# Hybrid decoder step on eight cores: the opening transfers ordered by need and held back, six raw weight buffers, x in 4 KB runs

## The chip, the cores and the metric

The kernel runs on all 8 cores of one Trainium2 chip, as one launch. The metric is the device time of one execution in microseconds, which is that of the slowest core.

## What is computed

One layer of a hybrid decoder for a prompt of 2048 positions and eight short samples. Every position is normalised, projected by `w_in`, passed through three mixers (dilated attention, RG-LRU, HGRN2) and projected by `w_out`:

```
h = rmsnorm(x, norm_g)                 # x: 2048 x 1024, f32
z = h @ w_in                           # columns: qa ka va ga xb gb qc fc ic gc
o_a = combine(dilated_branch(qa, ka, va, w, r) for (w, r) in DILATED) * silu(ga)
o_b = rg_lru(causal_conv(xb), ...) * silu(gb)
o_c = norm(hgrn2(silu(qc), 1 - g, ic, log(g))) * silu(gc)
y = rmsnorm(x + concat(o_a, o_b, o_c) @ w_out, final_norm_g)
```

The states (keys, values, convolution, LRU and HGRN2) are outputs too.

## The kernel before, in words

Each core owns 256 prompt positions and one sample of 8. What lies ahead of its own positions it computes itself: the 2048 positions that end with its own are cut into seven groups of 256 (`GROUPS`) and the own group of 264 (`NO`). Each group is read as two *halves* of 128 positions (the very last half has 136), numbered x0, x1, x2 and so on: x0 and x1 belong to group 0, x2 and x3 to group 1.

A product of f32 precision is made of three matmuls on TensorE, hi by hi, hi by lo and lo by hi. So each half of x and each tile of weights goes through a chain first.

- A half of x (512 KB): SyncE loads it (L544). ScalarE squares it (step X1, L801), VectorE sums over the eight 128-row blocks (L1043), TensorE adds over the partitions with a matmul with ones (XS, L1406), ScalarE takes Ln and Exp (X2, L809 and L811), VectorE multiplies block by block (L1051, eight instructions), ScalarE rounds to `h_hi` (X3, L818), and GpSimd subtracts to get `h_lo` (L734; for x1 alone VectorE, L1058).
- A weight tile (512 KB, w0, w1, ...): SyncE loads it into one of four raw buffers `w_big` (L522), ScalarE rounds two halves of it to `w_hi` (step W, L835), VectorE subtracts to get `w_lo` (L1063).

A *product* (P0, P1, ...; L1352 to L1354) is 24 matmuls: one k tile of 128 columns over a group's 256 positions, or all 384 v columns for 128 positions. In the first pass a group (a *visit*) has three k products, which need both halves of the group and one weight tile each (w0, w1, w2), and then two v products, which need w3, w4 and w5 together. So group 0 is P0 to P4, group 1 P5 to P9, group 2 P10 to P14. After seven groups comes the own group with all gates, then a second pass over the groups (LRU, with attention blocks between) and a third (HGRN2), then `w_out`, residual, final norm and the store of y.

The order is written out by hand. `plan()` makes one list `steps`; each engine's function walks that list and issues its part of each step, so the order within an engine is that of the list and no engine overtakes itself. `post[i]` holds what is to be issued behind product Pi: the evacuation of Pi (`out`), the next weight tiles, and the x chain of the next group (X1 twice behind a group's first product, XS and X2 of its first half behind the second product, XS, X2 and both X3 behind the third). ScalarE does all squares, Ln, Exp, roundings and evacuations in this order.

SyncE issues every DMA, in the same order and with the waits in its own instruction stream, so a wait there holds all DMAs behind it. At the start (step `const`, L579 to L589) it issues x0, the parameters, x1, w0 to w3, x2 and four constants without any wait. There are three raw x buffers (`x["r"] = s % 3`): half s + 3 is loaded in step X3 of half s (L615), once GpSimd has finished with the buffer. The same step of a group's second half stores `h_hi` and `h_lo` of the group (1 MB each, L620 and L621) to DRAM for the later passes. There are two buffers of `h_hi` and `h_lo` for groups; ScalarE writes group g + 2 into the buffer of group g once the stores of g have landed (L817). With four raw weight buffers w4 waits for w0 to be split, w5 for w1.

x lies in DRAM as [1024, positions]: a half is 8 pieces of 512 bytes for each partition. The output y is stored as [1024, 264] in three DMAs (L697), in pieces of 1056 bytes.

```
 613     elif k == "X3":
             i, x = s[1], xs[s[1]]
             load_x(i + 3)
             if i % 2 and x["g"] < NG:
                 ...
                 sp.wait_ge(S["h_lo"], i + 1)
                 dma(d_hi[g], flat(h_hi[r])).then_inc(S[f"h_store{r}"], 16)
                 dma(d_lo[g], flat(h_lo[r])).then_inc(S[f"h_store{r}"], 16)
```

Of the kernel before, what the change touches and what calls it, by code (L numbers as in the profile page):

```python
# [1679 lines left out]
```

## Time and profile before

| what | value |
|---|---|
| median of 3 runs | 758.15 us (755.2, 758.15, 791.34) |
| the profiled execution | 757.42 us |
| its span (slowest core, core 5) | 755.9 us |
| spans of the 8 cores | 746.8 to 755.9 us |
| PE (matmul) busy | 696.3 us, 92% of the span |
| DVE, ACT, POOL busy | 452.0, 368.5, 182.5 us |

The profile is of one execution on its slowest core. PE is TensorE, DVE VectorE, ACT ScalarE, POOL GpSimd, SP SyncE; SPq rows are DMA issues. PEclk is the clock that TensorE was granted, as a share of full speed. A row of a timeline gives the start, the duration, the engine, the line, the operation with output and input, and in brackets the idle time of that engine before it and what ended it.

### The profile page before, as it was taken

The page shows a single profiled execution, that of the slowest core. Times are in us where ns is not written, and L with a number is a line of the kernel's source. Part 1 is how long each engine was busy: PE and PEld are TensorE (multiplying, and loading weights), DVE is VectorE, ACT ScalarE, POOL GpSimd, SP SyncE. Part 2 cuts the span into 40 slices and gives each one's busy share as a digit, 9 for nine tenths or more (in the row PEclk, how much of TensorE's full clock was granted, in tenths as well). Part 3 has the DMA queues.
Part 4 walks back from the last instruction along what each step waited for, and adds up shares of the span by engine and source line. Part 5 has one row for each costly group of instructions (what it writes and reads, how often), then busy time and mean ns, then how long its engine had stood idle before and what let it go on. Part 6 is the DMA issues. An engine that isn't in the chain of part 4 may idle for free.

```text
span 755.9 us, 16823 instructions; the slowest of 8 cores (746.8 to 755.9 us)
## 1 busy us (share of the span) xinstructions
PE 696.3 (92%) x5240; PEld 649.9 (86%) x5240; DVE 452.0 (60%) x1016; ACT 368.5 (49%) x803; POOL 182.5 (24%) x214
## 2 busy tenths in 40 slices
PE   0579999999998999999999999889999999999995
PEld 0579999998888899888888888679999999998994
DVE  4545555572644354457457457867767777679734
ACT  3333333333525245655654665854545545457532
POOL 0122222220000210001001001244434335358430
PEclk9999999999999899999999999999999999999998
DMA  7866665645775833414131310337120321202202
GB/s 222 218 194 196 193 196 190 231 119 158 221 213 177 277 94 144 138 35 140 45 129 39 133 39 23 123 154 252 72 112 23 134 88 48 113 23 84 86 1 79
DMA packets 54421, 97.44 MB, mean 129 GB/s; under 512 B 15464, under 2 KB 42368, under 8 KB 49200
## 3 DMA queue, kind: packets, MB, share of 16 engines
q1 hardware_dynamic: 54336, 96.37, 40.3%
q8 instruction: 46, 0.75, 0.4%
q14 instruction: 39, 0.32, 0.1%
HBM read 73.47 MB, written 23.28 MB: 128 GB/s over the span
## 4 chain that ended last, share of the span: by engine, by line
PE 71%; DVE 11%; DMA 6%; ACT 4%; issue 4%; POOL 2%; SPq 1%; DVEq 0%; ACTq 0%; POOLq 0%
PE z L1352 18%; PE z L1354 16%; PE z L1353 16%; DVE x_raw L1051 5%; PE g L1382 3%; DMA w_big<-w 3%; PE g L1412 3%; POOL h_lo L734 2%; PE sc L1439 2%; PE sc L1494 2%; PE o L1516 2%; PE g L1506 1%; PE sc L1423 1%; DMA x_raw<-x 1%; ACT h_hi L818 1%
## 5 line engine op out<-in xcount | busy, mean ns | idle before, releaser
L1352 PE MATMUL z<-h_hi,w_hi 128*128 128x256 f32 (+1 forms) x942 | 280.1, 297 | 14.7 <-DVE h_lo L1058 8.1
L1353 PE MATMUL z<-h_lo,w_hi 128*128 128x256 f32 (+1 forms) x942 | 270.5, 287 | 0.0
L1354 PE MATMUL z<-h_hi,w_lo 128*128 128x256 f32 (+1 forms) x942 | 270.1, 287 | 0.0
L1352 PEld LDWEIGHTS z<-h_hi,w_hi 128*128 128x128 f32 x942 | 183.5, 195 | 23.7 <-issue 20.4
L1353 PEld LDWEIGHTS z<-h_lo,w_hi 128*128 128x128 f32 x942 | 183.6, 195 | 0.2
L1354 PEld LDWEIGHTS z<-h_hi,w_lo 128*128 128x128 f32 x942 | 183.3, 195 | 0.0
L1352 PE MATMUL z<-w_hi,h_hi 128*128 128x384 f32 (+1 forms) x272 | 95.7, 352 | 3.9 <-ACT kfar L852 3.9
L1354 PE MATMUL z<-w_hi,h_lo 128*128 128x384 f32 (+1 forms) x272 | 92.5, 340 | 0.0
L1353 PE MATMUL z<-w_lo,h_hi 128*128 128x384 f32 (+1 forms) x272 | 92.2, 339 | 0.0
L734 POOL TENSOR_TENSOR h_lo<-x_raw,h_hi 128x1024 fp32r<-128x1024 f32 (+1 forms) x15 | 37.9, 2527 | 125.4 <-ACT h_hi L818 125.4
L745 POOL TENSOR_TENSOR l_i<-l_i,l_sq 128x256 f32<-128x256 f32 (+1 forms) x24 | 18.6, 794 | 189.3 <-DVE l_sq L1243 189.3
L758 POOL TENSOR_TENSOR f_e<-f_e,f_l 128x256 f32<-128x256 f32 (+1 forms) x48 | 38.5, 802 | 91.5 <-ACT f_e L889 91.5
L1352 PEld LDWEIGHTS z<-w_hi,h_hi 128*128 128x128 f32 (+1 forms) x272 | 50.1, 184 | 7.6 <-issue 6.4
L1051 DVE SCALAR_TENSOR_TENSOR x_raw<-x_raw,par_sb,x_rs 128x128 f32<-128x128 f32 (+1 forms) x128 | 48.0, 448 | 8.7 <-ACT x_rs L811 8.7
L1353 PEld LDWEIGHTS z<-w_lo,h_hi 128*128 128x128 f32 (+1 forms) x272 | 50.3, 185 | 2.0 <-issue 0.7
L1354 PEld LDWEIGHTS z<-w_hi,h_lo 128*128 128x128 f32 (+1 forms) x272 | 50.1, 184 | 1.8 <-issue 0.8
L886 ACT ACTIVATE f_e<-z 128x256 f32<-128x256 f32 (+1 forms) x48 | 18.3, 381 | 66.4 <-PE z L1354 59.5
L1063 DVE TENSOR_TENSOR w_lo<-w_big,w_hi 128x512 fp32r<-128x512 f32 x48 | 30.5, 686 | 27.4 <-ACT w_hi L835 26.9
L1223 DVE TENSOR_SCALAR l_xc<-l_pad,par_sb 128x256 f32<-128x256 f32 x24 | 9.9, 413 | 56.8 <-ACT l_misc L873 56.5
L1101 DVE TENSOR_TENSOR_SCAN f_cum<-ones,f_e 128x256 f32<-128x256 f32 x42 | 38.3, 912 | 8.7 <-POOL f_e L758 8.7
L1043 DVE TENSOR_REDUCE x_sum<-x_sq 128x128 f32<-128x1024 f32 (+1 forms) x8 | 16.0, 1999 | 40.8 <-ACT x_sq L801 40.8
L1225 DVE SCALAR_TENSOR_TENSOR l_xc<-l_pad,par_sb,l_xc 128x256 f32<-128x256 f32 x72 | 34.9, 484 | 8.5 <-DVE l_xc L1223 0.5
(268 smaller groups left out, 1214.9 us busy)
## 6 DMA issues: line engine op xcount, KB each, us to landing
h_hi<-d_hi SPq DMA_DIRECT2D x13, 1024.0 KB, 5.1
h_lo<-d_lo SPq DMA_DIRECT2D x13, 1024.0 KB, 7.8
w_big<-w SPq DMA_DIRECT2D x24, 512.0 KB, 6.5
x_raw<-x SPq DMA_DIRECT2D x15, 512.0 KB, 5.1
d_hi<-h_hi SPq DMA_DIRECT2D x7, 1024.0 KB, 6.9
d_lo<-h_lo SPq DMA_DIRECT2D x7, 1024.0 KB, 9.9
wo_raw<-wo SPq DMA_DIRECT2D x9, 512.0 KB, 3.9
d_v<-v_st SPq DMA_DIRECT2D x16, 192.0 KB
```

Source lines behind the costliest of these rows:

```text
L734: V.tensor_tensor(h_lo[x["slot"]][:, :, cols], x_view(x_raw[x["r"]], x["n"]), h_hi[x["slot"]][:, :, cols], ALU.subtract).then_inc(S["h_lo" ...
L745: V.tensor_tensor(l_i[u % LB][:, 0:n], l_i[u % LB][:, 0:n], l_sq[u % LB][:, 0:n], ALU.mult).then_inc(S["l_in"], 1)
L758: V.tensor_tensor(lg, lg, l1, ALU.subtract).then_inc(S["f_lg"], 1)
L1051: ins = STT(out=raw[:, c, :], in0=raw[:, c, :], scalar=pc(PN, c), in1=x_rs[i % 2][:, 0:n], op0=ALU.mult, op1=ALU.mult)
L1063: TT(lo, raw, hi, ALU.subtract).then_inc(S["w_lo_dve"], 1)
L1101: V.tensor_tensor_scan(cum[:, 0:n], keep, f_e[u % 2][:, 0:n], 0.0, ALU.mult, ALU.add).then_inc(S["f_cum"], 1)
L1225: ins = STT(out=dst, in0=src[:, j:j + n], scalar=tap, in1=dst, op0=ALU.mult, op1=ALU.add)
L1352: mm(dst, a_hi, b_hi, start=start, stop=False)
L1353: mm(dst, a_hi, b_lo, start=False, stop=False)
L1354: return mm(dst, a_lo, b_hi, start=False, stop=stop)
L1382: ins = mm(g[:w, t0:t0 + w], left[:, t0:t0 + w], right[:, t0:t0 + w], start=True, stop=True)
L1412: mm(bank(s + (x,))[:, 0:e["n"]], wbd[:, x, e["c"], :], l_xc[e["u"] % LB][:, 0:e["n"]], start=True, stop=True).then_inc(S["g_done"], 1)
```

## The change

- The opening transfers (`const`): x0 and x1 first, then the parameters and w0, without a wait. Then each load is held until an earlier one has landed: w1 until x0, w2 until x1, w3 until w0, w4 until w1, w5 until w2, x2 until w2, x3 until w3, x4 until w4.
- Six raw weight buffers for the start: w4 and w5 go to `w_first`, which lies over memory that is used later (`s_kv`), so they no longer wait for w0 and w1 to be split. w6 to w9 are loaded from the third group on (`WL`), and so are the four constants (`consts`).
- Five raw x buffers instead of three (the two new ones lie over `mix`); half s + 5 is loaded in step X3 of half s.
- The stores of h leave step X3: for group g they are a step `D` of their own, behind the fourth product of groups 0 and 1, and for later groups two products ahead of the group's first one.
- The host lays x out half by half as [128 partitions, 8 blocks x 128 positions], so that a half is one run of 4 KB for each partition; the residual input and y are laid out in long runs too.
- The sum over the eight blocks becomes three additions of halves (512, 256, 128 columns) instead of one reduction.
- `h_lo` of x0 moves from GpSimd to VectorE. ScalarE gets a small Square ahead of everything, which loads its table.

```diff
-RAWS = 4
+RAWS, RAWS0 = 4, 6
+XR = 5
...
-        x["r"] = s % 3
+        x["r"] = s % XR
...
+    for v in range(own_visit):
+        post[first_of[v] + 3 if v < 2 else first_of[v] - 2].append(("D", visits[v][1]))
+    post[first_of[2] + 1].append(("consts",))
+    for i in range(RAWS0, RAWS0 + RAWS):
+        post[first_of[2] + i - RAWS0 + 2].append(("WL", i))
...
+    w_first = nc.alloc_sbuf_tensor_at("w_first", [P, RAWS0 - RAWS, D], F32, offset=end)
...
-            dma(x_view(x_raw[r], n), i_x.rearrange("(k p) t -> p k t", p=P)[:, :, x["t0"]:x["t0"] + n]).then_inc(S[f"x_in{r}"], 16)
+            dma(x_raw[r][:, 0:KD * n], i_x[:, KD * x["t0"]:KD * (x["t0"] + n)]).then_inc(S[f"x_in{r}"], 16)
...
                 load_x(0)
+                load_x(1)
                 dma(par[:], i_par).then_inc(S["par_in"], 16)
-                load_x(1)
-                for i in range(RAWS):
+                load_w(0)
+                sp.wait_ge(S["x_in0"], 16)
+                load_w(1)
+                sp.wait_ge(S["x_in1"], 16)
+                load_w(2)
+                for i in range(3, RAWS0):
+                    sp.wait_ge(S[raw_in(i - 3)[0]], 16)
                     load_w(i)
-                load_x(2)
+                for i in range(3):
+                    sp.wait_ge(S[raw_in(i + 2)[0]], 16)
+                    load_x(i + 2)
+            elif k == "consts":
                 dma(ident[:], i_ident).then_inc(S["const_in"], 16)
...
             elif k == "X3":
-                i, x = s[1], xs[s[1]]
-                load_x(i + 3)
-                if i % 2 and x["g"] < NG:
-
-                    g, r = x["g"], x["slot"]
-                    sp.wait_ge(S["h_lo"], i + 1)
-                    dma(d_hi[g], flat(h_hi[r])).then_inc(S[f"h_store{r}"], 16)
-                    dma(d_lo[g], flat(h_lo[r])).then_inc(S[f"h_store{r}"], 16)
+                load_x(s[1] + XR)
+            elif k == "D":
+
+                g = s[1]
+                i, r = 2 * g + 1, xs[2 * g]["slot"]
+                sp.wait_ge(S["h_lo"], i + 1)
+                dma(d_hi[g], flat(h_hi[r])).then_inc(S[f"h_store{r}"], 16)
+                dma(d_lo[g], flat(h_lo[r])).then_inc(S[f"h_store{r}"], 16)
...
-                    dma(o_y[m0 * P:m1 * P, :].rearrange("(m p) t -> p m t", p=P), y_x[:, m0:m1, :]).then_inc(S["y_store"], 16)
+                    dma(o_y[:, m0 * NO:m1 * NO], y_x[:, m0:m1, :].rearrange("p m t -> p (m t)")).then_inc(S["y_store"], 16)
...
-                V.reduce_sum(x_sum[i % 2][:, 0:n], x_view(w_raws[1 - i % 2], n).rearrange("p k t -> p t k"), AX).then_inc(S["x_sum"], 1)
+                sq = w_raws[1 - i % 2]
+                link(TT(sq[:, 0:4 * n], sq[:, 0:4 * n], sq[:, 4 * n:8 * n], ALU.add))
+                link(TT(sq[:, 0:2 * n], sq[:, 0:2 * n], sq[:, 2 * n:4 * n], ALU.add))
+                TT(x_sum[i % 2][:, 0:n], sq[:, 0:n], sq[:, n:2 * n], ALU.add).then_inc(S["x_sum"], 1)
...
-            elif s == ("X3", 1):
-                x = xs[1]
+            elif k == "X3" and s[1] < 2:
+                x = xs[s[1]]
                 cols = slice(x["off"], x["off"] + x["n"])
-                dve.wait_ge(S["h_hi"], 2)
-                dve.wait_ge(S["h_lo"], 1)
+                dve.wait_ge(S["h_hi"], s[1] + 1)
```

SyncE's first DMAs before, with what each waits for. x_raw_52, 53 and 61 are the three raw x buffers; h_hi_46 and h_lo_49 hold the even groups, h_hi_47 and h_lo_50 the odd ones:

```order
L544 DMA x_raw_52<-x 128x8x128
L581 DMA par_sb<-par 128x69
L544 DMA x_raw_53<-x 128x8x128
L522 DMA w_big<-w 128x1024 x4
L544 DMA x_raw_61<-x 128x8x128
L522 DMA w_big<-w 128x1024 [waits w_lo_dve]
L544 DMA x_raw_52<-x 128x8x128 [waits h_lo]
L544 DMA x_raw_53<-x 128x8x128 [waits h_lo]
L620 DMA d_hi<-h_hi_46 128x2048 [waits h_lo]
L621 DMA d_lo<-h_lo_49 128x2048
L522 DMA w_big<-w 128x1024 [waits w_lo_dve] x5
```

The same place in the changed kernel (buffers 52, 53, 61, 62, 63):

```order
L558 DMA x_raw_52<-x 128x1024
L558 DMA x_raw_53<-x 128x1024
L596 DMA par_sb<-par 128x69
L536 DMA w_big<-w 128x1024
L536 DMA w_big<-w 128x1024 [waits x_in0]
L536 DMA w_big<-w 128x1024 [waits x_in1]
L536 DMA w_big<-w 128x1024 [waits w_in0]
L536 DMA w_first<-w 128x1024 [waits w_in1]
L536 DMA w_first<-w 128x1024 [waits w_in2]
L558 DMA x_raw_61<-x 128x1024 [waits w_in2]
L558 DMA x_raw_62<-x 128x1024 [waits w_in3]
L558 DMA x_raw_63<-x 128x1024 [waits wf_in0]
```

w5 (the first of the last five `w_big` rows before, now the second `w_first`) stood behind x3, x4 and both stores of group 0; now it stands ahead of x2.

Further on SyncE's order in the changed kernel, from the load of x5 to the stores of group 2 (v_st_73 and 74 are the staging buffers of the v products):

```order
L558 DMA x_raw_52<-x 128x1024 [waits h_lo]
L558 DMA x_raw_53<-x 128x1024 [waits h_lo]
L558 DMA x_raw_61<-x 128x1024 [waits h_lo]
L558 DMA x_raw_62<-x 128x1024 [waits h_lo]
L653 DMA d_v<-v_st_73 128x384 [waits v_out]
L645 DMA d_hi<-h_hi_46 128x2048 [waits h_lo]
L646 DMA d_lo<-h_lo_49 128x2048
L653 DMA d_v<-v_st_74 128x384 [waits v_out]
L558 DMA x_raw_63<-x 128x1024 [waits h_lo]
L558 DMA x_raw_52<-x 128x1024 [waits h_lo]
```

The stores of group 0 stand behind the loads of x7 and x8, whose waits are for `h_lo` of x2 and x3, that is of group 1.

VectorE's first rows before (x_sum_55 and 56 and x_rs_57 and 58 belong to even and odd halves):

```order
L1043 TENSOR_REDUCE x_sum_55<-x_sq 128x128
L1043 TENSOR_REDUCE x_sum_56<-w_raw 128x128
L1051 SCALAR_TENSOR_TENSOR x_raw_52<-x_raw_52,par_sb,x_rs_57 128x128 x8
L1051 SCALAR_TENSOR_TENSOR x_raw_53<-x_raw_53,par_sb,x_rs_58 128x128 x8
L1063 TENSOR_TENSOR w_lo<-w_big,w_hi 128x512 x2
L1058 TENSOR_TENSOR h_lo_49<-x_raw_53,h_hi_46 128x8x128
L1063 TENSOR_TENSOR w_lo<-w_big,w_hi 128x512 x8
```

and in the changed kernel:

```order
L1076 TENSOR_TENSOR x_sq<-x_sq 128x512
L1077 TENSOR_TENSOR x_sq<-x_sq 128x256
L1078 TENSOR_TENSOR x_sum_55<-x_sq 128x128
L1076 TENSOR_TENSOR w_raw<-w_raw 128x512
L1077 TENSOR_TENSOR w_raw<-w_raw 128x256
L1078 TENSOR_TENSOR x_sum_56<-w_raw 128x128
L1086 SCALAR_TENSOR_TENSOR x_raw_52<-x_raw_52,par_sb,x_rs_57 128x128 x8
L1086 SCALAR_TENSOR_TENSOR x_raw_53<-x_raw_53,par_sb,x_rs_58 128x128 x8
L1097 TENSOR_TENSOR w_lo<-w_big,w_hi 128x512 x2
L1092 TENSOR_TENSOR h_lo_49<-x_raw_52,h_hi_46 128x8x128
L1092 TENSOR_TENSOR h_lo_49<-x_raw_53,h_hi_46 128x8x128
```

Each reduction became three additions, and both subtractions of group 0 stand on VectorE behind the split of w0. TensorE's order is the same in both kernels.

## Rows read from the trace of the kernel before

**Rows 1.** Spans and mean granted clock, the slowest core.

```profile
core 5: 755.9 us, clock 0.978
```

**Rows 2.** Stretches: busy us (count) of PE, PEld, DVE, ACT, POOL, PEclk, DMA share, GB/s.

```profile
0.00:23.45 23.45, 1.53 (x5) 1.03 (x5) 10.55 (x22) 9.87 (x15) 4.11 (x9) 1.00 0.75 214
23.45:30.88 7.43, 7.42 (x48) 7.22 (x48) 4.04 (x7) 2.78 (x6) 0.00 (x0) 1.00 0.92 264
...
33.96:38.86 4.90, 4.90 (x28) 4.71 (x28) 1.45 (x1) 0.00 (x0) 0.00 (x0) 0.69 0.95 237
...
42.78:52.74 9.96, 9.96 (x48) 9.96 (x49) 4.11 (x16) 3.17 (x5) 5.42 (x2) 0.83 0.48 127
52.74:71.13 18.39, 17.55 (x125) 17.23 (x124) 10.54 (x18) 7.75 (x15) 4.79 (x2) 1.00 0.64 198
```

**Rows 3.** Waits of PE over the span: total us, times, longest.

```profile
PE g L1406 <- DVE x_sum L1043: 16.9, 3, 11.5
...
PE z L1352 <- POOL h_lo L734: 6.5, 6, 1.1
```

**Rows 4.** Timeline of ACT, 0 to 45 us.

```profile
6.92 1.28 ACT L801 ACT_TABLE_LOAD   x1 [6.92 <-DMA x_raw<-x]
...
11.31 1.06 ACT L801 ACTIVATE w_raw<-x_raw 128x1024 f32<-128x1024 f32 x1 [2.04 <-DMA x_raw<-x]
...
28.10 0.39 ACT L852 ACTIVATE kfar<-z 128x256 f32<-128x256 f32 x1 [6.30 <-PE z L1354]
...
40.40 1.15 ACT L835 ACTIVATE w_hi<-w_big 128x512 fp32r<-128x512 f32 x2 [7.67 <-DMA w_big<-w]
```

**Rows 5.** Timeline of DVE, 12 to 25 us.

```profile
12.46 1.90 DVE L1043 TENSOR_REDUCE x_sum<-w_raw 128x128 f32<-128x1024 f32 x1 [1.22 <-ACT w_raw L801]
...
14.29 4.28 DVE L1051 SCALAR_TENSOR_TENSOR x_raw<-x_raw,par_sb,x_rs 128x128 f32<-128x128 f32 x16
18.48 1.29 DVE L1063 TENSOR_TENSOR w_lo<-w_big,w_hi 128x512 fp32r<-128x512 f32 x2
22.08 1.23 DVE L1058 TENSOR_TENSOR h_lo<-x_raw,h_hi 128x1024 fp32r<-128x1024 f32 x1 [2.31 <-POOL h_lo L734]
```

**Rows 6.** DMA by stretch: us, PEclk, mean share of the DMA engines, GB/s.

```profile
11.30:20.00 8.70, 1.00 0.92 307
51.00:53.00 2.00, 1.00 0.94 224
57.00:62.00 5.00, 1.00 1.00 393
```

**Rows 7.** DMA issues of the whole span, median us from issue to landing.

```profile
h_hi<-d_hi SPq DMA_DIRECT2D x13, 1024.0 KB, 5.1
...
wo_raw<-wo SPq DMA_DIRECT2D x9, 512.0 KB, 3.9
...
y<-y_x SPq DMA_DIRECT2D x1, 264.0 KB, 3.1
```

**Rows 8.** Timelines of ACT, DVE, POOL and PE, 61 to 72 us (group 2's chain).

```profile
61.84 0.39 ACT L852 ACTIVATE kfar<-z 128x256 f32<-128x256 f32 x1 [2.05 <-PE z L1354]
...
62.79 1.04 ACT L818 ACTIVATE h_hi<-x_raw 128x1024 fp32r<-128x1024 f32 x1
...
62.99 4.34 DVE L1051 SCALAR_TENSOR_TENSOR x_raw<-x_raw,par_sb,x_rs 128x128 f32<-128x128 f32 x8 [0.90 <-ACT x_rs L811]
...
63.98 2.41 POOL L734 TENSOR_TENSOR h_lo<-x_raw,h_hi 128x1024 fp32r<-128x1024 f32 x1 [12.47 <-ACT h_hi L818]
...
71.37 0.35 PE L1352 MATMUL z<-h_hi,w_hi 128*128 128x256 f32 x1 [1.07 <-POOL h_lo L734]
```

**Rows 9.** Timeline of SP's queue: the first issue and that of group 1's last store.

```profile
1.06 0.45 SPq L544 DMA_DIRECT2D x_raw<-x  x1
...
52.63 0.42 SPq L621 DMA_DIRECT2D d_lo<-h_lo  x1
```

**Rows 10.** DMA issues between 48 and 66 us, us from issue to landing.

```profile
d_lo<-h_lo SPq DMA_DIRECT2D x1, 1024.0 KB, 11.5
```

More of the change, by code:

```diff
@@ L63 @@
 CHUNKS = [(0, P), (P, P), (OWN, NT)]
+XPARTS = [(t, P) for t in range(0, PRE, P)] + [(PRE, NO - P), (PRE + NO - P, P)]
 PN, PF, PCW, PCB, PBA, PBX, PLAM, PH0, PCS, PGN, PLB, PFLAG, NPAR = 0, 8, 16, 28, 31, 34, 37, 40, 43, 52, 55, 61, 69
@@ L307, in build @@
     i_kc, i_vc, i_s0 = inp("kc", [4, P, NCH * KPIECE]), inp("vc", [NSK, AW]), inp("s0", [P, NH * HD])
-    o_y, o_k, o_v, o_vs = out("y", [D, NO]), out("ko", [AW, NO]), out("vo", [OWN, AW]), out("vso", [NT, AW])
+    o_y, o_k, o_v, o_vs = out("y", [P, KD * NO]), out("ko", [AW, NO]), out("vo", [OWN, AW]), out("vso", [NT, AW])
     o_small, o_st, o_ss = out("small", [P, NCH * 8]), out("st", [P, NH * HD]), out("ss", [P, NH * HD])
@@ L330, in build @@
     mix, hq = sb("mix", [P, 9, NO]), sb("hq", [P, NH, NO])
-    x_raw.append(nc.alloc_sbuf_tensor_at("x_raw2", [P, KD * XW], F32, offset=end - 4 * NH * NO))
+    x_raw += [nc.alloc_sbuf_tensor_at(f"x_raw{2 + r}", [P, KD * XW], F32, offset=end - 4 * (NH + 9) * NO + 4 * r * KD * XW) for r in range(XR - 2)]
     x_view = lambda t, n: t[:, 0:KD * n].rearrange("p (k t) -> p k t", k=KD)
@@ L387, in build @@
     w_raw_last = nc.alloc_sbuf_tensor_at("w_raw_last", [P, D], F32, offset=st_end)
-    raw_of = lambda i: w_big[:, i % RAWS, :] if i < NWA else w_raw_last[:] if i == NW - 1 else w_raws[i % 2][:, 0:D]
+    first_raw = lambda i: RAWS <= i < RAWS0
+    big_raw = lambda i: i if i < RAWS else (i - RAWS0) % RAWS
+    raw_before = lambda i: i - RAWS0 if i < RAWS0 + RAWS else i - RAWS
+    raw_of = lambda i: (w_first[:, i - RAWS, :] if first_raw(i) else w_big[:, big_raw(i), :] if i < NWA else w_raw_last[:] if i == NW - 1
+                        else w_raws[i % 2][:, 0:D])
+    raw_in = lambda i: (f"wf_in{i - RAWS}", 16) if first_raw(i) else (f"w_in{big_raw(i)}", 16 * (1 if i < RAWS else (i - RAWS0) // RAWS + 2))
     wo_raw = [nc.alloc_sbuf_tensor_at(f"wo_raw{r}", [P, D], F32, offset=x_at + 16 * AW + 4 * D * r) for r in range(2)] + [wo_last]
@@ L591, in _ @@
                 i = s[1]
-                if i + RAWS < NWA:
+                if i >= RAWS0 and i + RAWS < NWA:
                     load_w(i + RAWS)
@@ L637, in _ @@
             elif k == "s0":
+                for ended in w_ended(RAWS0 - 1):
+                    sp.wait_ge(*ended)
                 dma(s_mask[:], i_smask).then_inc(S["sm_in"], 16)
@@ L729, in _ @@
                 x = xs[s[1]]
-                if s[1] == 1:
+                if s[1] < 2:
                     continue
+                if s[1] == 2:
+                    pool.wait_ge(S["h_lo"], 2)
                 cols = slice(x["off"], x["off"] + x["n"])
@@ L788, in _ @@
             k = s[0]
-            if k == "par":
+            if k == "const":
+                act.wait_ge(S["zeroed"], 1)
+                A(dp[:, 6, :], ones[:, 0:NCH], ACT.Square)
+            elif k == "par":
                 act.wait_ge(S["par_own"], 1)
@@ L827, in _ @@
                 if i < NWA:
[L828 removed]
+                    act.wait_ge(S[raw_in(i)[0]], raw_in(i)[1])
                 elif i < NW:
@@ L1667 @@
     last = CORES - 1
-    y = [np.asarray(r[c]["y"]) for c in range(CORES)]
+    y = [np.asarray(r[c]["y"]).reshape(P, KD, NO).transpose(1, 0, 2).reshape(D, NO) for c in range(CORES)]
     k = [np.asarray(r[c]["ko"]).T for c in range(CORES)]
```

18 lines of the change are left out of this document (10 added, 8 removed).

## Prediction, made before the changed kernel ran

> **What bounds the kernel now.** I read the cores first: core 5 is the slowest and sets the time [rows 1]. Its TensorE is the bound almost everywhere, so the table by stretches is next, cut where TensorE stopped or began [rows 2]. The reader should see three holes. TensorE has 1.53 us of work until 23.45; it stands from 30.88 to 33.96 (3.08 us) and from 38.86 to 42.78 (3.92 us). Behind each hole it also runs at half clock for a while: the mean granted clock is 0.69 and 0.83 in the two stretches that follow [rows 2]. From 52.74 on it waits only about 1.1 us per group. The waits of TensorE confirm it: 16.9 us in three waits for the sums of squares (the start and the second hole), and six waits for GpSimd's `h_lo` with 6.5 us together [rows 3].
>
> What ended each hole is in the timelines. The start is one chain: x0 lands at 6.92, then ScalarE loads its table (1.28 us), x1 lands at 11.31 [rows 4], and VectorE reduces until 14.36, multiplies until 18.57, splits w0 until 19.77, stands 2.31 us until GpSimd has written `h_lo` of x0, and subtracts until 23.31 [rows 5]. The second hole is the sum of x2, queued on VectorE and ScalarE behind w3 and w4. The third is w5: ScalarE stood 7.67 us for it, until 40.40 [rows 4]. In SyncE's order before, w5 stands behind x3, x4 and the two 1 MB stores of group 0.
>
> **The start, step by step.** x0 and x1 are now first, 4 KB runs, and only the parameters and w0 are behind them. A 512 KB load of 4 KB runs landed 3.9 us after issue, a 1 MB load 5.1 [rows 7]. The first issue is at 1.06 [rows 9] and the barrier ahead of it is unchanged, so my estimate is x0 at 5.0 and x1 at 6.3. Bounds for x1: 6.2 (1 MB in 5.1 us) and 11.31 (as now); I take the lower end, since the present loads share their queue with four weight tiles issued behind them without a wait, and since runs of 512 bytes move slower: x alone moved 224 GB/s at a share of 0.94, the stores in long runs 393 at 1.00 [rows 6].
>
> The Trainium skill (DMA: Bandwidth & Descriptors, Specifications) puts the smallest transfer at line rate at 512 bytes; by that rule the longer runs of x would gain nothing. The rows on 224 and 393 GB/s disagree with it here, but they are not from the same moment, so the case stays below as a rival with 750.9 us.
>
> From x1 at 6.3: square 1.06 [rows 4], to 7.4. Three additions instead of 1.90 [rows 5]: 512 columns cost 1.29 / 2 = 0.65 [rows 5], the halves of that about 0.35 and 0.2, and two links between them some 0.1 each, 1.4 together; bounds 1.2 (no link cost) and 1.9. So 8.8. The multiplications start about 0.5 later (Ln and Exp of x0, whose sum was ready 1.4 earlier) and take 4.28, to 13.6; the split of w0 1.29, to 14.9; both subtractions on VectorE 2 x 1.23, to 17.3 [rows 5]. P0 starts 0.14 later as before: 17.45 instead of 23.45. **Gain 6.0.** The table load is covered by the wait for x0. w0 is needed at 11; as third load it lands at about 8.5.
>
> **Until the end of group 0.** P0 and P1 keep their 7.43 us [rows 2], slow clock at the start included; they need w1 and w2, which land before 12. Evacuation of P0 comes 4.65 after its start (28.10 - 23.45), the sum of x2 5.86 after that (33.96 - 28.10) [rows 2, 4]: rounding of w3 and w4, squares, reduction. All stays in ScalarE's and VectorE's order, only the reduction is 0.45 shorter. So the second hole stays: the sum at 17.45 + 4.65 + 5.41 = 27.5, P1 ends at 24.9, hole 2.6 instead of 3.08. I let the half clock stay too: 4.90 us for P2 with both sums [rows 2], to 32.4. x2 must have landed by 25: it is the ninth load; if each held load takes 6 us and three are in flight, it lands at 20 at the latest, some 5 us of margin.
>
> The third hole goes. w5 no longer waits for w1 or the stores; it lands at 16 to 20 and is split on VectorE by about 30. Behind P2 the v products follow at once, and without the hole no half clock: 9.96 at 0.83 [rows 2] is 8.3 at full, to 40.7.
>
> **What is late next.** P5 needs `h_lo` of x3. This chain starts with P2's evacuation (32.3) and its order is unchanged. One group later it took 71.37 - 61.84 = 9.53 us [rows 8]; in it VectorE's eight multiplications take 4.34 us beside GpSimd's subtraction instead of half of 4.28. So P5 starts at 32.3 + 9.5 = 41.8, a new wait of 1.1 us, the one that groups 2 to 7 have already. Before, P5 started at 52.74 [rows 2]. **Gain at P5 10.9 us**: 6.0 at the start, 0.5 in the second hole, 3.9 and 1.7 from the third, less the new 1.1 and roundings.
>
> **The stores of group 0 and 1.** They move from the first free moment to behind x7 and x8, whose waits are for `h_lo` of group 1. So SyncE issues group 0's last store at about 43.3 (41.6 for x8, then three issues of 0.4 to 0.5). Queued behind that wait are also `d_v` and all later DMAs. Who waits: ScalarE's `h_hi` of x4, due 10.05 us after P5 (62.79 - 52.74) [rows 2, 8], at 51.9. Group 1's store landed 11.5 us after its issue at 52.63, behind x loads in short runs [rows 9, 10]; here that gives 54.8, 2.9 late. This costs nearly nothing: `h_hi` of x4 finished at 63.83 and ScalarE stood until VectorE was done with x5 at 67.3 [rows 8], so some 3 us are slack, and if GpSimd starts later the multiplications run in 2.2 instead of 4.34, a gain of up to 0.9. I take 0; range -0.9 to +1.5, and the same once more for group 1's stores at x6.
>
> The last edits: the constants and w6 to w9 (2.8 MB) move to the third group, where DMA is busy 0.64 [rows 2] and nothing needs them before the own group; 0. The deeper x buffers: 0, since x is not what the 1.1 us per group wait for. The last y store, 3.1 us to landing [rows 7], in longer runs: 0.2, between 0 and 1.
>
> **Sum.** 10.9 + 0.2 = 11.1 off the profiled execution's 757.42 gives 746.3. (That execution is 0.7 below the median of 758.15; against the median it is 747.1.)
>
> **Rivals.**
> - *More than that.* The clock stays up behind the 2.6 us hole: no row shows a hole of this length in the first pass, 1.07 us does not drop it, 3.08 does [rows 2, 8]. Then P2 with its sums takes 4.90 x 0.69 = 3.4, 1.5 less. With the 0.9 twice from the later stores and y at its best, 757.42 - 11.1 - 1.5 - 1.8 - 0.6 = 742.4.
> - *x comes no earlier.* If eight cores reading at once, not the run length or the loads behind, set x1's 11.31, then sum at 13.8, multiplications to 18.2, P0 at 22.1; all later steps shift by 4.65: 750.9. For it: moving 214 GB/s at a share of 0.75 in that stretch [rows 2] is not little. Against: 307 GB/s at 11.3 to 20, all weights in 4 KB runs, with all cores reading [rows 6].
> - *The late stores stop ScalarE (slower).* Place: `h_hi` of x4 and of x6. If x8, `d_v` and group 0's stores (2.8 MB) move at only 127 GB/s, as in 42.78 to 52.74 [rows 2], they land 22 us after 42, at 64: 12 late, 9 beyond the slack. For group 1, x9, x10, `d_v` and its stores (3.35 MB) take 26 us: 16 late, 13 beyond. Then 746.3 + 22 = 768. It decides from about 5.5 us beyond the slack in each of the two groups, where the whole gain is gone. Against: the stores ran at 393 GB/s once they flowed [rows 6]; the 127 is low because the queue was idle half the time (share 0.48).
>
> **How the numbers follow.** Forecast 0.60 (own range 744 to 749, from x1 up to 1 us either way and the stores' range), more 0.20, x no earlier 0.12, stores 0.08. A measurement of this kernel tells about 2%, 15 us, from no change, so faster means below 743.0: nearly all of the second case and nothing else, 0.18. Slower by over 2% (above 773) is half of the last: 0.04. The rest, 0.78, lies within. The range reaches from the middle of the second case to past the third: 740.5 to 752.5, which leaves out the stores' case and a tail.
>
> **What would show it.** Right: no table load behind x0; x1's square at about 6.3; P0 at 17 to 18; a hole of 2 to 3 us ahead of the sum of x2; no wait for w5; a wait of about 1 us for `h_lo` ahead of P5 at 41 to 43. Wrong: x1 after 9; ScalarE standing ahead of `h_hi` of x4 or x6 with TensorE standing ahead of P10 or P15 for more than 2 us; new waits for DMA in the own group.

## The result, and the profile after

The changed kernel took 748.04 us (median of 5 runs), the kernel before 756.58 us beside it: ratio 0.988, 95% interval 0.9867 to 0.9892, so 8.2 to 10.1 us less. Forecast were 11.1 us less. One of the five runs, 761.39 us, was in a slower state, in which the cores of one die take longer at a lower granted clock; ratios are taken from the other runs alone. By the bound of 2% this is no change that a measurement of this kernel tells for certain; by the interval it is a gain of 1.2%.

Which core is the slowest changed: it was core 5 [rows 1], it is now core 2. Two of the eight cores of the changed kernel, span and granted clock:

```profile
core 2: 747.3 us, clock 0.979
...
core 4: 739.9 us, clock 0.988
```

The cores lie 7 us apart while the whole change is worth 9, so the comparison below is made twice: row against row on the slowest core, and as a mean over the eight cores. PEclk 0.50 is the lower of the two levels of TensorE's clock (1.2 GHz), 1.00 the upper (2.4 GHz).

The stretches of core 2, cut as in [rows 2] where TensorE stopped or began (busy us and count of PE, PEld, DVE, ACT, POOL, then PEclk, DMA share, GB/s):

```profile
0.00:19.46 19.46, 1.54 (x5) 1.04 (x5) 10.65 (x27) 10.08 (x16) 0.53 (x8) 1.00 0.83 236
19.46:27.24 7.78, 7.77 (x48) 7.57 (x48) 4.04 (x7) 2.79 (x6) 0.00 (x0) 1.00 0.91 291
30.02:35.18 5.16, 5.16 (x29) 5.12 (x30) 4.26 (x13) 0.90 (x4) 0.00 (x0) 0.67 0.02 5
35.18:44.46 9.28, 8.32 (x48) 8.04 (x48) 4.33 (x8) 4.07 (x8) 4.78 (x2) 1.00 0.17 57
44.46:63.04 18.58, 17.63 (x125) 17.34 (x125) 7.21 (x22) 7.00 (x14) 4.72 (x2) 1.00 0.55 182
63.04:81.64 18.60, 17.63 (x124) 17.34 (x125) 7.20 (x22) 6.26 (x12) 4.74 (x2) 1.00 0.93 268
81.64:101.37 19.73, 18.09 (x124) 17.48 (x125) 9.26 (x22) 7.06 (x13) 4.79 (x2) 1.00 1.03 300
```

The first product starts at 19.46 instead of 23.45. The second hole is still there, 27.24 to 30.02 (2.78 us), and so is a granted clock of half for a part of the stretch behind it (0.67 as a mean). The third hole is gone: from 35.18 TensorE works at full clock through the v products, and in the 9.28 us up to P5 it stands 0.95. The last three rows are groups 1 to 3, and the DMA share in them rises from 0.55 to 0.93 and 1.03: that is where the moved stores now lie, and on this core the third of them is 1.1 us longer than the others.

TensorE's waits on core 2 (us in total, times, longest), which answer to [rows 3]:

```profile
PE g L1440 <- DVE x_sum L1078: 14.5, 4, 9.2
PE z L1386 <- POOL h_lo L763: 7.2, 7, 1.1
```

The waits for GpSimd's `h_lo` became seven instead of six: the new one is P5's. The first half of the chain is on ScalarE [rows 4] and VectorE [rows 5]; on core 2 now:

```profile
1.34 1.28 ACT L820 ACT_TABLE_LOAD   x1 [1.34 <-POOL l_misc L752]
...
6.18 1.06 ACT L833 ACTIVATE x_sq<-x_raw 128x1024 f32<-128x1024 f32 x1 [3.33 <-DMA x_raw<-x]
8.86 1.06 ACT L833 ACTIVATE w_raw<-x_raw 128x1024 f32<-128x1024 f32 x1 [1.62 <-DMA x_raw<-x]
24.45 0.39 ACT L884 ACTIVATE kfar<-z 128x256 f32<-128x256 f32 x1 [5.38 <-PE z L1388]
```

```profile
10.02 0.69 DVE L1076 TENSOR_TENSOR w_raw<-w_raw 128x512 f32<-128x512 f32 x1 [1.06 <-ACT w_raw L833]
10.81 0.43 DVE L1077 TENSOR_TENSOR w_raw<-w_raw 128x256 f32<-128x256 f32 x1
11.34 0.29 DVE L1078 TENSOR_TENSOR x_sum<-w_raw 128x128 f32<-128x128 f32 x1
11.55 4.29 DVE L1086 SCALAR_TENSOR_TENSOR x_raw<-x_raw,par_sb,x_rs 128x128 f32<-128x128 f32 x16
15.76 1.29 DVE L1097 TENSOR_TENSOR w_lo<-w_big,w_hi 128x512 fp32r<-128x512 f32 x2
16.96 2.35 DVE L1092 TENSOR_TENSOR h_lo<-x_raw,h_hi 128x1024 fp32r<-128x1024 f32 x2
```

The table is loaded long before x0 lands. From x1's square on, VectorE never stands: sum, products, split and both subtractions follow each other to 19.3, and P0 starts 10.6 us after that square (before 23.45 - 11.31 = 12.1). But the square itself is at 8.86, not at 6.3.

As a mean over the eight cores, and so free of the choice of a core, the times at which TensorE sums the squares of a half, in us:

| sum of | before | after | gain |
|---|---|---|---|
| x1 | 14.57 | 11.46 | 3.1 |
| x2 | 34.44 | 29.91 | 4.5 |
| x3 | 39.14 | 34.65 | 4.5 |
| x4 (group 2) | 58.07 | 50.16 | 7.9 |
| x6 (group 3) | 76.78 | 68.56 | 8.2 |
| x8 (group 4) | 95.48 | 87.81 | 7.7 |
| x10 (group 5) | 114.17 | 106.92 | 7.3 |
| x15 (own group) | 154.68 | 147.42 | 7.3 |
| end | 751.2 | 742.9 | 8.3 |

There are two steps up (the start, the third hole), one step down of about 0.9 in groups 3 and 4, and 1.0 up behind the own group. Of that 1.0, some 0.6 is the store of y: its last DMA landed 2.5 us after issue, 3.1 before [rows 7]. The other 0.4 has no row of its own.

### The profile page after: what moved, and what is told of

Read it like the earlier page. It is cut to its first block, busy times and chain, and to the rows that moved or that the text cites. A ratio compares the mean times of both kernels' runs of the same rounds, so it can differ in the third digit from the quotient of the medians.

```text
span 747.3 us, 16895 instructions; the slowest of 8 cores (739.9 to 747.3 us)
## 1 busy us (share of the span) xinstructions
PE 696.8 (93%) x5240; PEld 650.2 (87%) x5240; DVE 442.1 (59%) x1049; ACT 368.4 (49%) x804; POOL 178.0 (24%) x213
## 4 chain that ended last, share of the span: by engine, by line
PE 74%; DVE 10%; DMA 5%; issue 4%; ACT 4%; POOL 3%; SPq 0%; DVEq 0%; ACTq 0%; POOLq 0%
PE z L1386 18%; PE z L1387 16%; PE z L1388 16%; DVE x_raw L1086 4%; PE g L1416 3%; DMA d_lo<-h_lo 3%; PE g L1446 3%; POOL h_lo L763 2%; PE sc L1473 2%; PE sc L1528 2%; PE o L1550 2%; PE g L1540 1%; PE sc L1457 1%; ACT h_hi L850 1%; DMA x_raw<-x 1%
## 5 line engine op out<-in xcount | busy, mean ns | idle before, releaser
L763 POOL TENSOR_TENSOR h_lo<-x_raw,h_hi 128x1024 fp32r<-128x1024 f32 (+1 forms) x14 | 33.5, 2400 | 122.4 <-ACT h_hi L850 122.4
L1086 DVE SCALAR_TENSOR_TENSOR x_raw<-x_raw,par_sb,x_rs 128x128 f32<-128x128 f32 (+1 forms) x128 | 45.9, 432 | 12.2 <-ACT x_rs L843 12.2
L1097 DVE TENSOR_TENSOR w_lo<-w_big,w_hi 128x512 fp32r<-128x512 f32 x44 | 28.1, 687 | 20.7 <-ACT w_hi L867 20.1
L931 ACT ACTIVATE l_r<-g,dpar 128x256 f32<-128x256 f32 (+1 forms) x24 | 11.4, 475 | 44.8 <-PE g L1446 44.7
## 6 DMA issues: line engine op xcount, KB each, us to landing
d_lo<-h_lo SPq DMA_DIRECT2D x7, 1024.0 KB, 11.2
```

The source lines that it names most:

```text
L763: V.tensor_tensor(h_lo[x["slot"]][:, :, cols], x_view(x_raw[x["r"]], x["n"]), h_hi[x["slot"]][:, :, cols], ALU.subtract).then_inc(S["h_lo" ...
L1086: ins = STT(out=raw[:, c, :], in0=raw[:, c, :], scalar=pc(PN, c), in1=x_rs[i % 2][:, 0:n], op0=ALU.mult, op1=ALU.mult)
L1097: TT(lo, raw, hi, ALU.subtract).then_inc(S["w_lo_dve"], 1)
```

## The experiments

Each ratio is to the kernel before, run beside it on the same chip. The edits are abridged; `...` stands for lines left out. "P0" (its start) and "x1's square" are means over the eight cores of the profiled run; in the profile above they are 19.0 and 8.4, before 23.4 and 11.2.

### What x1's landing hangs on

**x in short runs again**, order and holds as changed:

```diff
-dma(x_raw[r][:, 0:KD * n], i_x[:, KD * x["t0"]:KD * (x["t0"] + n)])
+dma(x_view(x_raw[r], n), i_x.rearrange("(k p) t -> p k t", p=P)[:, :, x["t0"]:x["t0"] + n])
```

> The changed kernel with x back in 512-byte runs; the order of the transfers, the holds, the buffers and all else as changed. Theory: the length of the runs matters; two loads of x at 224 GB/s instead of over 300 land x1 at 11 to 12 us instead of 7.1 to 9.6 (the eight cores of the changed kernel), P0 starts 2 to 3 us later, and the ratio to the kernel before is 0.991 to 0.992 instead of 0.988. Rival (512 bytes already move at line rate, as the Trainium skill, DMA: Bandwidth & Descriptors, Specifications, has it): x1 within 0.7 us of where it was, ratio 0.987 to 0.989.

Measured: 752.62 us, ratio 0.9903 (0.9891 to 0.9916). x1's square 10.6, P0 21.2. The slowest core (core 6): ScalarE, and the stretches from 1.5 to 10 us, the columns as above:

```profile
10.96 1.06 ACT L833 ACTIVATE w_raw<-x_raw 128x1024 f32<-128x1024 f32 x1 [1.65 <-DMA x_raw<-x]
```

```profile
1.50:6.00 4.50, 0.00 (x0) 0.00 (x0) 0.00 (x0) 1.33 (x2) 0.00 (x0) 1.00 0.59 108
6.00:10.00 4.00, 0.00 (x0) 0.00 (x0) 0.58 (x1) 1.06 (x1) 0.00 (x0) 1.00 0.90 191
```

The same two stretches of the changed kernel's core 2:

```profile
1.50:6.00 4.50, 0.00 (x0) 0.00 (x0) 0.00 (x0) 1.33 (x2) 0.00 (x0) 1.00 0.80 178
6.00:10.00 4.00, 0.77 (x2) 0.50 (x2) 1.41 (x3) 2.11 (x2) 0.00 (x0) 1.00 0.89 288
```

These two cores are the extremes of the second stretch (0.90 and 0.89 busy, 191 and 288 GB/s), in which w0 moves too. As means over the eight cores the two stretches have 131 and 231 GB/s with short runs (share 0.72 and 0.92), 199 and 273 in the changed kernel (0.84 and 0.91): the difference has the same sign and is smaller in the second. The run length gives 2.2 us at P0, half of the gain at the start. It also gives most of x1's: without the long runs the new order brings x1's square to 10.6, which is only 0.6 ahead of the kernel before (11.2; 12.1 in the run with one thing moved, below, whose start is that of the kernel before). The Trainium skill (DMA: Bandwidth & Descriptors, Specifications) puts line rate at 512 bytes and up; by that this kernel would have equalled the changed one. The measurement disagrees.

**No holds.** All loads of the start issued at once in the changed order:

```diff
-                load_w(0)
-                sp.wait_ge(S["x_in0"], 16)
-                load_w(1)
-                sp.wait_ge(S["x_in1"], 16)
-                load_w(2)
-                for i in range(3, RAWS0):
-                    sp.wait_ge(S[raw_in(i - 3)[0]], 16)
+                for i in range(RAWS0):
                     load_w(i)
                 for i in range(3):
-                    sp.wait_ge(S[raw_in(i + 2)[0]], 16)
                     load_x(i + 2)
```

> The changed kernel without the holds: x0, x1, parameters, w0 to w5, x2, x3, x4 issued one behind the other in the same order. Theory that holding back matters: the weights behind x1 share the DMA engines with it, x1 lands at 10 to 11 us as before the change, P0 starts about 2 us later, ratio 0.990 to 0.992. Rival: each DMA engine takes its queue in order, so x1 lands where it was (7.1 to 9.6 us) within 0.7 us, w5 and x2 land earlier without use, ratio 0.987 to 0.989.

Measured: 750.2 us, 0.9875 (0.9862 to 0.9888); x1's square 8.5, P0 19.1. My theory fell: the holds do nothing for x1 or P0. What remains of the change to the transfers of the start is their order and the run length, and by the run above the run length is the larger part.

**x0 and x1 alone in the queue.** The opposite: nothing else is issued until both have landed.

```diff
+                sp.wait_ge(S["x_in0"], 16)
+                sp.wait_ge(S["x_in1"], 16)
                 dma(par[:], i_par).then_inc(S["par_in"], 16)
                 load_w(0)
-                sp.wait_ge(S["x_in0"], 16)
                 load_w(1)
-                sp.wait_ge(S["x_in1"], 16)
                 load_w(2)
```

> Changed kernel, but SyncE waits for x0 and x1 before it issues the parameters and w0, w1, w2: the two first halves have the queue to themselves. Theory (the loads issued behind x0 and x1 take a share of the same DMA engines and delay them): x1's square moves from 7.1 to 9.6 us (mean 8.4) to about 6.3, as forecast, and since w0 then lands at about 11 to 12, still ahead of its split at 14 to 15, the first product starts about 2 us earlier, at about 17 us on average. Rival (eight cores that read at once set the landing, or the two loads' own transfer does): x1's square stays at 8 to 8.8 on average, the first product does not move or comes later by up to 1 us because w0 is late.

Measured: 749.06 us, 0.9868 (0.9853 to 0.9883); x1's square 7.75, P0 18.7. Core 4, ScalarE (on its neighbour, core 5, x1's square is at 7.10):

```profile
8.53 1.06 ACT L833 ACTIVATE w_raw<-x_raw 128x1024 f32<-128x1024 f32 x1 [1.28 <-DMA x_raw<-x]
```

The changed kernel, run again on the same chip, had 8.7 and 19.3. So it is neither theory nor rival as written: the loads behind cost x1 some 0.7 to 0.9 us of the 2.1 that I missed, the rest stays with nothing queued behind. What sets that rest is open. At P0 only 0.3 to 0.6 arrives, as on some cores w0 is now late: on core 4 ScalarE waits 1.05 us for it, and P0 starts 11.35 after x1's square, not 10.6.

### The start's chain

**Table load behind x0, one reduction, `h_lo` of x0 on GpSimd**, all else as changed:

```diff
-                link(TT(sq[:, 0:4 * n], sq[:, 0:4 * n], sq[:, 4 * n:8 * n], ALU.add))
-                link(TT(sq[:, 0:2 * n], sq[:, 0:2 * n], sq[:, 2 * n:4 * n], ALU.add))
-                TT(x_sum[i % 2][:, 0:n], sq[:, 0:n], sq[:, n:2 * n], ALU.add)...
+                V.reduce_sum(x_sum[i % 2][:, 0:n], x_view(w_raws[1 - i % 2], n)..., AX)...
...
-                A(dp[:, 6, :], ones[:, 0:NCH], ACT.Square)
...
-            elif k == "X3" and s[1] < 2:
+            elif k == "X3" and s[1] == 1:
```

> The changed kernel with the old chain on the engines: no Square ahead, so the table is loaded behind x0; one reduction instead of three additions; h_lo of x0 on GpSimd. All transfers as changed. Theory (with x1 landing at 7 to 9.6 us the table load of 1.28 us is hidden by the wait for x1; the additions give 0.4 us, the subtraction on VectorE 1.1): P0 starts 1.3 to 1.9 us later, ratio 0.990. Rival (the table load is on the path): P0 2.5 to 3.2 us later, ratio 0.9915 to 0.993.

Measured: 753.17 us, 0.9933 (0.9912 to 0.9955); P0 21.6, 2.6 later. Core 3, ScalarE, VectorE and GpSimd:

```profile
4.71 1.28 ACT L830 ACT_TABLE_LOAD   x1 [4.71 <-DMA x_raw<-x]
...
8.69 1.06 ACT L830 ACTIVATE w_raw<-x_raw 128x1024 f32<-128x1024 f32 x1 [1.62 <-DMA x_raw<-x]
```

```profile
9.85 1.91 DVE L1072 TENSOR_REDUCE x_sum<-w_raw 128x128 f32<-128x1024 f32 x1 [0.80 <-ACT w_raw L830]
...
19.55 1.22 DVE L1087 TENSOR_TENSOR h_lo<-x_raw,h_hi 128x1024 fp32r<-128x1024 f32 x1 [2.39 <-POOL h_lo L763]
```

```profile
15.78 3.60 POOL L763 TENSOR_TENSOR h_lo<-x_raw,h_hi 128x1024 fp32r<-128x1024 f32 x1 [14.39 <-ACT h_hi L847]
```

Of the 2.6 us, 0.4 is x1, which came later in this run (8.8). The other 2.2 are the chain, 12.8 us from x1's square to P0 instead of 10.6. On core 3 it is 1.6: 0.3 from the reduction, 1.3 from the wait for GpSimd (2.39) that replaces a subtraction of 1.2 on VectorE. Up to 2.7 it is where x0 lands late, so that the table load pushes x0's reduction into x1's way: x0's square at 8.26 and x1's at 9.22 on core 4. The rival's size was nearly the right one (0.9933 for 0.9915 to 0.993), its cause, the table load on the path, only where x0 lands late.

### The third hole

**The kernel before, with one thing moved**: the stores of group 0 behind w5 (the later groups' stores keep their place).

```diff
-                load_x(i + 3)
-                if i % 2 and x["g"] < NG:
+                load_x(s[1] + 3)
+            elif k == "D":
...
+    for v in range(own_visit):
+        post[0 if v == 0 else first_of[v - 1] + 2].append(("D", v))
```

> The kernel before with one edit: the stores of group 0 stand behind the loads of w5 to w8 in SyncE's order, no longer in front of them. Theory: w5 lands at 31 to 34 us instead of at 40, so the third hole shrinks from 3.9 us to under 1 and the half clock behind it goes; P5 starts 4 to 5.5 us earlier where the clock dropped, 3 to 4 elsewhere; ratio 0.993 to 0.996. Rival (w5 was late because all transfers of the start are slow, whatever their order): the hole keeps over 2.5 us, ratio 0.998 to 1.002.

Measured: 756.24 us, 0.9952 (0.9939 to 0.9965). Core 5, TensorE's waits from P0 to P5 (the full list of waits over 0.1 us; P3 has none):

```profile
22.99 0.55 PE L1355 MATMUL z<-h_hi,w_hi 128*128 128x256 f32 x1 [8.07 <-DVE h_lo L1061]
...
34.26 0.46 PE L1409 MATMUL g<-x_sum,ones 128*128 128x128 f32 x2 [3.09 <-DVE x_sum L1046]
...
48.71 0.36 PE L1355 MATMUL z<-h_hi,w_hi 128*128 128x256 f32 x1 [0.96 <-POOL h_lo L737]
```

The third hole is gone with four raw buffers and without holds, and the wait of 0.96 ahead of P5 is there at once. 3.6 us of the 9 (0.0048 x 757) come from this one move. As a mean over the cores, x3's sum to x4's takes 15.5 us in this run and in the changed kernel, 18.9 before: the move gives all that the changed kernel gains there.

**Four raw buffers in the changed kernel**; w4 and w5 wait until w0 and w1 are split, behind x2 to x4:

```diff
-    first_raw = lambda i: RAWS <= i < RAWS0
-    big_raw = lambda i: i if i < RAWS else (i - RAWS0) % RAWS
+    first_raw = lambda i: False
+    big_raw = lambda i: i % RAWS
...
+                load_w(4)
+                load_w(5)
```

> The changed kernel with four raw weight buffers: w4 and w5 wait until w0 and w1 have been split, and stand behind x2, x3 and x4 in SyncE's order, ahead of all stores. Theory (the third hole came from the stores of group 0 in front of w5, not from the number of buffers): w5 is issued at about 22 us and lands at 27 to 28, ScalarE needs it at about 29, TensorE has no wait ahead of P3, ratio 0.987 to 0.989. Rival (the buffers closed the hole): w5 lands after 32 us, a wait of 2 to 4 us ahead of P3 and a drop of the clock behind it, ratio 0.992 to 0.995.

Measured: 749.32 us, 0.9865 (0.9852 to 0.9878), and no wait ahead of P3. The two extra buffers are not needed; w5's place in the queue is.

### The second hole

**w3 to w5 split and x2 squared ahead of P0's evacuation** in the changed kernel:

```diff
-             ("W", 1), ("W", 2)]
+             ("W", 1), ("W", 2), ("W", 3), ("W", 4), ("W", 5), ("X1", 2)]
...
-            post[i] += [("W", 3), ("W", 4)] if i == 0 else [("W", 5)]
```

> The changed kernel with w3, w4 and w5 split and x2 squared ahead of P0's evacuation, in the 5 us in which ScalarE and VectorE stand idle for P0. Theory (the second hole is the order on ScalarE and VectorE, not data that comes late): the hole of 2.8 us ahead of the sum of x2 goes to under 0.5 and the half clock behind it too, P5 starts 3.5 to 4.7 us earlier, ratio 0.982 to 0.984. Rival (w5 or x2 land too late for it): ScalarE waits for a DMA ahead of P0's evacuation, the hole keeps over 1.5 us, ratio over 0.986.

Measured: 745.76 us, 0.9831 (0.9809 to 0.9852). The sum of x4 comes at 45.9 (mean) instead of 50.2. Core 2 from P0 to P5:

```profile
19.61:27.50 7.89, 7.74 (x49) 7.57 (x50) 7.68 (x14) 5.44 (x10) 0.00 (x0) 1.00 0.97 296
27.50:40.32 12.82, 11.87 (x76) 11.53 (x77) 7.36 (x19) 5.09 (x11) 4.78 (x2) 1.00 0.21 65
```

The hole and the half clock behind it are gone: the granted clock is 1.00 up to P5, and P0 to P5 takes 20.7 us, 25.0 in the changed kernel (44.46 - 19.46). The second hole was worth 4.3 us up to P5, and the change left it; at the end the mean over the cores is 3.6 lower.

### The moved stores

**Stores of group 0 at the end of the start, of group 1 behind its second X3**, run twice, the second time beside the changed kernel itself:

```diff
-    for v in range(own_visit):
-        post[first_of[v] + 3 if v < 2 else first_of[v] - 2].append(("D", visits[v][1]))
+    start.append(("D", 0))
+    for v in range(1, own_visit):
+        post[first_of[0] + 2 if v < 2 else first_of[v] - 2].append(("D", visits[v][1]))
```

> The changed kernel with the stores of groups 0 and 1 back right behind their h_lo (group 0 behind the loads of x5 and x6, group 1 behind x7 and x8). In the changed kernel's trace ScalarE stood up to 2.2 and 3.2 us for the stores of groups 0 and 1 ahead of h_hi, and up to 7 us for a store of v ahead of P13's evacuation, and the eight cores lose 0.3 to 2.4 us, 1.1 on the mean, between the second and third product of group 3 and of group 4's chain. Theory (the late stores cost this): both waits go, the ratio is 0.986 to 0.987 instead of 0.988. Rival (the v store waits behind group 2's stores, constants and weights, which stay): the wait at P13 keeps over 4 us and the ratio stays at 0.988. Rival 2: the early stores delay x2 to x4 and w5, the second hole grows, ratio over 0.989.

> The changed kernel again, unaltered, beside the next one on one chip: 747 to 750 us, ratio 0.986 to 0.990; first product at about 19 us on average, group 4's first product at about 101 us.

> Changed kernel with the stores of group 0 issued at once and those of group 1 behind the second half's chain, again, now beside the changed kernel on one chip. Theory (the late stores cost about 1 us in groups 3 and 4, and this is kept to the end): mean span of the cores about 1 us below that of the changed kernel, ratio lower by 0.001 to 0.0015. Rival (the microsecond is given back in the own group or in the later passes): ratio and mean span within 0.5 us of the changed kernel's.

Measured: the first time 749.94 us, 0.9886 (0.9872 to 0.99), no gain. Side by side the changed kernel took 750.05 us, 0.9872 (0.9852 to 0.9891), and early stores 748.97 us, 0.9867 (0.9853 to 0.9882): the ratios do not tell them apart. The traces do, up to group 5. ScalarE's waits for DMA in the changed kernel, core 2 of the profile above:

```profile
56.86 2.01 ACT L850 ACTIVATE h_hi<-x_raw 128x1024 fp32r<-128x1024 f32 x2 [2.18 <-DMA d_lo<-h_lo]
75.45 2.01 ACT L850 ACTIVATE h_hi<-x_raw 128x1024 fp32r<-128x1024 f32 x2 [2.19 <-DMA d_lo<-h_lo]
84.58 0.49 ACT L880 ACTIVATE v_st<-z 128x384 f32<-128x384 f32 x1 [6.74 <-DMA d_v<-v_st]
```

SyncE's queue there:

```profile
63.76 0.38 SPq L645 DMA_DIRECT2D d_hi<-h_hi  x1
64.19 0.44 SPq L646 DMA_DIRECT2D d_lo<-h_lo  x1
64.72 1.15 SPq L645 DMA_DIRECT2D d_hi<-h_hi  x1
65.92 0.74 SPq L646 DMA_DIRECT2D d_lo<-h_lo  x1
66.76 0.69 SPq L653 DMA_DIRECT2D d_v<-v_st  x1
```

and what TensorE had of it:

```profile
81.64 0.36 PE L1386 MATMUL z<-h_hi,w_hi 128*128 128x256 f32 x1 [0.97 <-POOL h_lo L763]
88.19 0.46 PE L1440 MATMUL g<-x_sum,ones 128*128 128x128 f32 x2 [0.56 <-DVE x_sum L1078]
```

The two waits of 2.2 us for `h_hi` cost TensorE nothing here (P15 waits 0.97, no more than P5). The third one does: the store of a v product, 192 KB, is issued at 66.76 behind 4 MB of `h_hi` and `h_lo` of groups 1 and 2; ScalarE stands 6.74 us ahead of P14's evacuation (the expectation calls it P13's), which uses the same staging buffer. P14 itself ended at 80.67 (81.64 - 0.97), so the evacuation is 3.9 us late, and with it ScalarE's work for the next group: TensorE stands for x8's sum. All eight cores have this wait, 4.66 to 7.34 us.

The wait for `h_hi` goes both ways. Where it is about 1 us (0.88 to 1.18 on cores 0, 1, 3, 4 and 6) P15 has no wait at all and comes 1.1 to 1.2 us earlier, since VectorE's eight multiplications, then all but done when GpSimd starts, take 2.19 us (core 3) instead of 4.34 beside it [rows 8]; at 2.2 it evens out, as here on core 2, and above it costs: in the changed kernel's repetition, on core 4, ScalarE stands 3.59 us for it, and TensorE 2.33 ahead of P15 instead of 1.07:

```profile
78.33 2.01 ACT L850 ACTIVATE h_hi<-x_raw 128x1024 fp32r<-128x1024 f32 x2 [3.59 <-DMA d_lo<-h_lo]
```

```profile
84.47 0.35 PE L1386 MATMUL z<-h_hi,w_hi 128*128 128x256 f32 x1 [2.33 <-POOL h_lo L763]
```

With early stores both waits are gone up to 99 us, and each group takes 18.7 us on every core; in the changed kernel group 3 takes 18.7 to 22.3. Side by side, the sums of x6 lie at 68.96 (changed) and 68.94 (early stores), those of x10 at 107.01 and 106.34, of x15 at 147.52 and 146.84: the late stores cost 0.65 us as a mean, between x6's sum and x10's, what is lost and won in these groups taken together. The mean span of the cores is 744.0 and 743.3. That fits the loss being kept to the end, but a difference of 0.7 is not settled by these runs.

### All of it together

**Early stores, w3 to w5 and both x squares early, and the sums of a group's second half behind its second product:**

```diff
-            at_k = (0, 0, 1, 1, 2, 2, 2, 2)
-            early = v > 1 and k == 0
+            at_k = (0, 0, 1, 1, 1, 1, 2, 2)
+            early = v > 1 and k < 2
```

> The changed kernel with e4 and e6 together, both squares of the next group ahead of its first evacuation, and the sum and rstd of its second half behind the second product of the group before instead of the third. Theory (the 1.1 us per group are the chain from the third product's evacuation to h_lo): no wait for h_lo ahead of P5 to P35, 6 to 7 us less beside the 4.6 of e6 and up to 1 of e4, ratio 0.972 to 0.976. Rival (VectorE and GpSimd, not the order, set the 1.1 us): the waits stay at about 1 us and the ratio is that of e6 less 0.001.

Measured: 737.62 us, 0.9719 (0.9705 to 0.9734), the fastest of all, 21 us below the kernel before (0.0281 x 757). The slowest core (core 4): from P0 to x3's sum, on to 37.00 within group 0's v products, and then two stretches of a group's length:

```profile
19.93:29.21 9.28, 8.37 (x50) 8.20 (x51) 8.51 (x16) 5.88 (x12) 0.00 (x0) 1.00 1.00 344
29.21:37.00 7.79, 7.79 (x52) 7.72 (x53) 4.29 (x16) 3.31 (x7) 2.73 (x2) 1.00 0.39 149
37.00:54.40 17.40, 17.40 (x126) 17.40 (x125) 7.02 (x22) 7.14 (x13) 4.77 (x2) 1.00 0.62 204
54.40:71.80 17.40, 17.40 (x126) 17.40 (x125) 7.02 (x22) 7.18 (x14) 5.26 (x3) 1.00 0.87 248
```

A group takes 17.4 us instead of 18.7 and TensorE's busy time in it equals its length: the wait of 1.07 us per group, which the prediction took as given, was set by the order too.

## Why the prediction came out as it did

The forecast time, 746.3, is 1.7 below the measured median, and 748.04 lies in its own range of 744 to 749. Its steps did not all hold, and that the time is so near is in part luck: the gain was 2.6 too large (11.1 for 8.5), and 0.8 of that is hidden because it was taken off an execution of 757.42, while the median beside the changed kernel was 756.58. One of its own signs of being wrong was also met on two cores: x1's square after 9 (9.57 and 9.22).

- **The start: the term was mis-sized, 4.4 instead of 6.0** (mean over the cores). The mechanism held: table load hidden, x0 and x1 first, no wait for GpSimd. The missed piece is x1's landing at 8.4 instead of 6.3: it was put at the lower end of the bounds, and the miss of 2.1 is twice the 1 us that the range allowed it. I took 1 MB in 5.1 us from loads in the middle of the kernel [rows 7]; at the start even alone in the queue x1's square came at 7.75. Whether that is because two neighbouring cores begin together, no run tried. The long runs, named as the second reason, are the larger one (2.2 us). The 307 GB/s held against the rival "x comes no earlier" were not all weights: x2, in short runs, and the constants were issued between 7.95 and 14.84 and lie in that stretch too. The first reason, "the present loads share their queue with four weight tiles", is worth what the loads still behind x1 cost, 0.7 to 0.9 of the 2.1. The chain behind it was 0.55 shorter than forecast (10.6 against 11.15): the additions took 1.6 instead of 1.4, but the multiplications followed the sum at once.
- **The second hole stays: right**, 2.78 us (forecast 2.6) with the half clock (0.67). The 0.5 expected there did not come: from P0 to x3's sum the mean gain is 0.1. TensorE's first matmuls, 0.21 us apart and later 0.12, stayed slow for 4.0 us behind P0's start instead of 3.1 (core 2, core 5 before), with a granted clock of 1.00 in both rows, so P0 and P1 took 7.78, not 7.43. What the hole was worth, 4.3 us on core 2, shows where it was taken away.
- **The third hole: right mechanism, too large.** Moving the stores behind w5 alone removes it, buffers and holds add nothing that these runs show. The row of 3.92 us was that of the slowest core, which had the longest third hole of the eight (1.69 to 3.92, mean 2.9). From x3's sum to x4's the mean gain is 3.4; forecast were 3.9 + 1.7 - 1.1 = 4.5, and of the missing 1.1 that difference of core 5 from the mean is 1.0.
- **The wait ahead of P5: right**, 0.95 us for `h_lo` (forecast 1.1); it came at 44.46, not at 41.8, by the start's error (2.0), the slow first products (0.35) and the hole (0.2).
- **The stores: taken as 0, cost 0.65 side by side** (0.9 from x6's sum to x10's against the kernel before), inside the range of -0.9 to +1.5. For `h_hi` the mechanism was right, the faster multiplications included; the slack is 2.2 to 2.3 us rather than some 3, as 2.2 us cost nothing and 3.6 cost 1.3. What I did not price, though I named it as queued there, was `d_v`: its reader is ScalarE's evacuation, and that one was 3.9 us late. The rival that priced the stores at 22 us had the place and not the size: the queue moved 268 to 300 GB/s, not 127.
- **The constants, w6 to w9 and the deeper x buffers at 0: right** as far as runs show; with early stores and the constants in their new place no group is longer. The deeper x buffers were not tried alone.
- **The store of y: 0.6, not 0.2**, within 0 to 1. The 0.4 more that the mean gains behind the own group is not explained.

Summed over the table, with the forecast in brackets: the start 4.4 (6.0), from P0 to x3's sum 0.1 (0.5), from there to x4's 3.4 (4.5), from x4's to the own group's -0.6 (0), behind that 1.0 (0.2). That makes 8.3 as a mean over the eight cores (11.1, after 0.1 of roundings). The median fell by 8.5 (756.58 - 748.04): the time is that of the slowest core, and the cores lie 7 us apart.

## What to carry to other kernels

Where one engine issues all loads in order, see what stands ahead of a late load before buying buffers: two stores moved behind w5 gave the whole third hole here, while two more buffers and the holds gave nothing that a run shows. At the start the length of the runs gave more than the order of the loads. When stores are moved back, price every reader of the queue behind them, the smallest transfer too. And read the price of a hole on all cores: core 5's third hole was the longest of the eight, 1.0 us above the mean.
